# A fused encoder block: v's weight halves moved in the opening loads, and stores, transposes and a weight load reordered in the middle

### Which function is being tuned?

```python
xn = rms_norm(h, norm1_g)
z = einsum('bsd,de->bse', xn, w_in)          # 1024 -> 2048
y_a = gmlp_spatial_gating(z[..., :1024], ...)  # gelu; u * (W_s LN(v) + b), blocks of 128 positions
y_b = conformer_conv_module(z[..., 1024:], ...)# a * sigmoid(g); 31-tap causal depthwise conv; LN; silu
h = h + einsum('bse,ed->bsd', concatenate([y_a, y_b]), w_out)
hn = rms_norm(h, norm2_g)
h = h + einsum('bsf,fd->bsd', silu(hn @ w_gate) * (hn @ w_up), w_down)   # hidden 2816
y = rms_norm(h, final_norm_g)
```

### Which lines change?

At the beginning GpSimd issues the first half of v's weights at once, where before it waited for x's first tile, and the second half once x's third tile has landed; each later quarter of `w_in` is issued one inverse root later. TensorE transposes the second tile after the first half product of v. In the middle: the stores of the gated input are issued ahead of the transposes and of the next x tiles; the preparation of the spatial weights, the bias and the scaled x tiles take other places in VectorE's order, with ScalarE's squares to match; `stage_E2` runs by row tile and no longer by channel block; the bias product comes before the fourth `z_b`; and of the first portion's gate and up weights the third chunk is loaded and waited for by itself.

```diff
@@ sync_program
+            store_h(0, 2)
             transpose_tile(tile_of(4))
-            store_h(0, 2)
+            store_h(0, 3)
             transpose_tile(tile_of(5))
-            store_h(0, 3)
             transpose_tile(tile_of(6))
...
             for g in range(1, NG):
-                if g < NG - 1:
-                    for k in range(4):
-                        sp.wait_ge(s["a_sq1"], tile_of(4 * g + k) + 1)
-                        load_x(4 * g + 4 + k)
-                else:
+                if g == NG - 1:
...
                 store_h(g, 1)
+                if g < NG - 1:
+                    for k in range(4):
+                        sp.wait_ge(s["a_sq1"], tile_of(4 * g + k) + 1)
+                        load_x(4 * g + 4 + k)
                 load_hs(g, 0)
@@ load_gate_up
-                for lo, hi, done in ((0, HEAD, f"d_wa_{b}"), (HEAD, n, f"d_wb_{b}")):
+                parts = ((0, HEAD, f"d_wa_{b}"), (HEAD, n, f"d_wb_{b}"))
+                if p == 0:
+                    parts = (parts[0], (HEAD, HEAD + 1, "d_wm"), (HEAD + 1, n, "d_wb_0"))
+                for lo, hi, done in parts:
+                    if p == 0 and lo == HEAD:
+                        gp.wait_ge(s["d_hs1"], 64 * NG)
                     lo, hi = 1024 * lo, 1024 * hi
-                    if p == 0 and lo:
-                        gp.wait_ge(s["d_hs1"], 64 * NG)
@@ pool_program
+            load_win(0, 0, 2048, "d_wv0")
             gp.memset(half, -0.5).then_inc(s["g_half"], 1)
             gp.wait_ge(s["g_half"], 1)
-            gp.wait_ge(s["d_x0"], 16)
-            load_win(0, 0, 2048, "d_wv0")
             x_rsqrt(0)
+            x_rsqrt(1)
+            gp.wait_ge(s["d_x2"], 16)
             load_win(0, 2048, 4096, "d_wv1")
-            x_rsqrt(1)
+            x_rsqrt(2)
             load_win(1, 0, 4096, "d_wb0")
-            x_rsqrt(2)
+            x_rsqrt(3)
             load_win(2, 0, 4096, "d_wb1")
-            x_rsqrt(3)
+            x_rsqrt(4)
             load_win(3, 0, 4096, "d_wu")
-            x_rsqrt(4)
@@ stage_E2 (called once a group, before once for each k)
-            def stage_E2(g, k):
-                b, lo = E2_BANKS[k], 512 * (k % 2)
-                if k % 2 == 0:
-                    wait_bank(b)
+            def stage_E2(g):
+                wait_bank(*E2_BANKS)
                 for j in range(4):
                     pe.wait_ge(s["a_cn"], 4 * g + j + 1)
-                    ins = pe.transpose(out=bank16(b)[:, lo + 128 * j:lo + 128 * j + 128],
-                                       in_=cn[j][:, 128 * k:128 * k + 128], identity=identb[:])
-                ins.then_inc(s["p_E2"], 1)
-                held[b] = (s["a_si"], 4 * g + k + 1)
+                    for k in range(4):
+                        b, lo = E2_BANKS[k], 512 * (k % 2)
+                        ins = pe.transpose(out=bank16(b)[:, lo + 128 * j:lo + 128 * j + 128],
+                                           in_=cn[j][:, 128 * k:128 * k + 128], identity=identb[:])
+                        if j == 3:
+                            ins.then_inc(s["p_E2"], 1)
+                            held[b] = (s["a_si"], 4 * g + k + 1)
@@ gate_up
-                pe.wait_ge(s[f"d_wa_{b}" if c < HEAD else f"d_wb_{b}"], 32 * load_count(p))
+                if p == 0 and c == HEAD:
+                    pe.wait_ge(s["d_wm"], 32)
+                else:
+                    pe.wait_ge(s[f"d_wa_{b}" if c < HEAD else f"d_wb_{b}"], 32 * load_count(p))
@@ tensor_program
             transposes(0, 0)
+            z_v_half(0, 0)
             transposes(1, 1)
-            z_v_half(0, 0)
...
                         if k == 2:
                             z_halo()
+                        if k == 3:
+                            pe.wait_ge(s["v_ones"], 1)
+                            pe.wait_ge(s["v_wst"], 2)
+                            wait_bank(7)
+                            pe.matmul(bank(7), lhsT=ones, rhs=tmp, start=True, stop=True).then_inc(s["p_rs"], 1)
+                            held[7] = (s["v_bias"], 1)
                         z_b(0, k)
...
@@ scalar_program
-                            x_square(4)
                         tanh(glu_of(0, k), ZB_BANKS[k][0])
-                        if k == 2:
-                            x_square(5)
-                            x_square(6)
-                    x_square(7)
+                        if k >= 2:
+                            x_square(2 * k)
+                            x_square(2 * k + 1)
@@ vector_program
                 if i == 0:
+                    glu(glu_of(0, 1), ZB_BANKS[1][1])
                     dve.wait_ge(s["d_wst"], 16)
                     dve.memset(wstf[64:128, :, 0:64], 0.0).then_inc(s["v_wst"], 1)
                     dve.wait_ge(s["v_wst"], 1)
                     dve.tensor_copy(out=wsT[:], in_=wstf).then_inc(s["v_wst"], 1)
-                    glu(glu_of(0, 1), ZB_BANKS[1][1])
...
-                    xs_tile(4)
                     glu(glu_of(0, 2), ZB_BANKS[2][1])
-                    xs_tile(5)
-                    glu(glu_of(0, 3), ZB_BANKS[3][1])
...
                     ins.then_inc(s["v_bias"], 1)
-                    xs_tile(6)
+                    xs_tile(4)
+                    glu(glu_of(0, 3), ZB_BANKS[3][1])
+                    xs_tile(5)
...
                     gate_u(i, h)
-                    if i == 0 and h == 1:
-                        xs_tile(7)
+                    if i == 0 and h < 2:
+                        xs_tile(6 + h)
```

More of the change, by code:

```diff
@@ L37 @@
     "d_cpk", "d_g1", "d_xh", "d_x0", "d_x1", "d_x2", "d_x3", "d_wb0", "d_wb1", "d_wv0", "d_wv1", "d_wu", "d_wst", "d_bsb", "d_wout",
-    "d_g2", "d_g3", "d_wa_0", "d_wa_1", "d_wb_0", "d_wb_1", "d_wd_0", "d_wd_1", "d_hsth", "d_hst0", "d_hst1", "d_hst2", "d_hst3", "d_hs0", "d_hs1",
+    "d_g2", "d_g3", "d_wa_0", "d_wa_1", "d_wb_0", "d_wb_1", "d_wm", "d_wd_0", "d_wd_1", "d_hsth", "d_hst0", "d_hst1", "d_hst2", "d_hst3", "d_hs0", "d_hs1",
     "d_T0", "d_T1", "d_y0", "d_y1", "d_y2", "d_y3",
@@ L623, in tensor_program @@
                             z_halo()
-                        z_b(0, k)
[L626 to L630, removed]
+                        if k == 3:
[4 more added lines that the diff above has]
+                            held[7] = (s["v_bias"], 1)
+                        z_b(0, k)
                 else:
@@ L639, in tensor_program @@
                     z_b(i, 2)
-                    for k in range(4):
-                        stage_E2(g, k)
+                    stage_E2(g)
                     z_b(i, 3)
```

### Where does the old version spend its time?

The page is one execution under the profiler, slowest core; times in us unless marked ns, Lnnn a source line. Parts: engine busy times, 40 slices in busy tenths (PEclk is TensorE's granted clock), DMA queues, the critical chain, the costliest instruction groups (busy, mean ns, idle before and its releaser), DMA issues.

```text
span 726.4 us, 11047 instructions; the slowest of 8 cores (716.9 to 726.4 us)
## 1 busy us (share of the span) xinstructions
PE 686.4 (94%) x3630; PEld 318.9 (44%) x3694; DVE 312.6 (43%) x372; ACT 182.2 (25%) x297; POOL 90.7 (12%) x214
## 2 busy tenths in 40 slices
PE   3989989999999899999999999999999999999994
PEld 1534544544444444444444444444444444444441
DVE  2467266256445235532333233333333333335657
ACT  4332543553443142001100110110101010113233
POOL 2222223223202011010100000100010000001112
PEclk9999999999999999999999999999999999999999
DMA  8979975272169534294241000630005300002224
GB/s 189 177 218 188 195 149 145 59 144 58 46 107 168 96 46 93 52 159 89 53 85 38 1 1 0 116 59 1 1 2 114 59 1 0 1 1 83 92 113 176
DMA packets 50998, 61.26 MB, mean 84 GB/s; under 512 B 31969, under 2 KB 42337, under 8 KB 49794
## 3 DMA queue, kind: packets, MB, share of 16 engines
q1 hardware_dynamic: 46482, 36.97, 20.5%
q0 software_dynamic: 4464, 23.59, 18.5%
HBM read 66.29 MB, written 10.52 MB: 106 GB/s over the span
## 4 chain that ended last, share of the span: by engine, by line
PE 75%; DMA 13%; issue 4%; DVE 3%; POOL 2%; ACT 1%; SPq 1%; POOLq 0%; DVEq 0%; ACTq 0%
PE psall L565 40%; PE psall L578 20%; PE psall L550 6%; DMA h_scratch<-arena 3%; DMA arena<-bsb 2%; PE psall L495 2%; PE psall L450 2%; DMA arena<-w_in 2%; PE psall L508 2%; DMA arena<-h_scratch 2%; DMA arena<-w_up 2%; POOL arena L330 1%; DMA arena<-x 1%; PE psall L535 1%; DMA arena<-arena 1%
## 5 line engine op out<-in xcount | busy, mean ns | idle before, releaser
L565 PE MATMUL psall<-arena 128*128 128x512 bf16 x1379 | 318.2, 382 | 4.5 <-DMA arena<-w_up 2.5
L565 PEld LDWEIGHTS psall<-arena 128*128 128x128 bf16 x1408 | 138.4, 98 | 171.6 <-issue 8.4
L578 PE MATMUL psall<-arena 128*128 128x512 bf16 x690 | 163.5, 379 | 2.0 <-DVE arena L930 1.2
L924 DVE TENSOR_TENSOR arena<-arena,psall 128x512 bf16<-128x512 f32 x88 | 60.5, 688 | 199.4 <-PE psall L565 191.4
L930 DVE TENSOR_TENSOR arena<-arena,psall 128x1024 f32<-128x1024 f32 x80 | 97.6, 1221 | 87.9 <-PE psall L578 87.9
L759 ACT ACTIVATE arena<-psall 128x512 f32<-128x512 f32 x88 | 52.2, 594 | 331.3 <-PE psall L565 331.3
L578 PEld LDWEIGHTS psall<-arena 128*128 128x128 bf16 x704 | 68.7, 98 | 85.0 <-issue 2.7
L682 ACT ACTIVATE arena<-arena 128x1024 bf16<-128x1024 f32 (+1 forms) x49 | 51.8, 1056 | 104.3 <-DVE arena L930 47.1
L450 PE MATMUL psall<-arena 128*128 128x512 bf16 x248 | 57.6, 386 | 1.9 <-DVE arena L872 1.2
L326 POOL TENSOR_SCALAR arena<-arena 128x1 f32<-128x1 f32 (+1 forms) x81 | 21.6, 267 | 297.4 <-ACT arena L682 222.2
L550 PE MATMUL psall<-arena 128*128 128x512 bf16 x251 | 55.6, 379 | 0.3
(11 more groups left out here) (59 smaller groups left out, 280.8 us busy)
## 6 DMA issues: line engine op xcount, KB each, us to landing
arena<-h_scratch SPq DMA_DIRECT2D x32, 270.0 KB, 6.7
arena<-x SPq DMA_DIRECT2D x16, 512.0 KB, 13.0
y<-arena SPq DMA_DIRECT2D x16, 512.0 KB, 2.6
arena<-w_gate POOLq DMA_DIRECT2D x8, 512.0 KB, 8.3
arena<-w_up POOLq DMA_DIRECT2D x8, 512.0 KB, 11.2
arena<-w_in POOLq DMA_DIRECT2D x3, 1024.0 KB, 18.5
arena<-w_down POOLq DMA_DIRECT2D x3, 1024.0 KB, 7.6
arena<-w_down POOLq DMA_DIRECT2D x2, 1280.0 KB, 18.0
```

The source lines that it names most:

```text
L565: ins = pe.matmul(bank(bk), lhsT=wt[:, 1024 * c + 128 * dc:1024 * c + 128 * dc + 128], rhs=hnT[g][:, dc, :], start=(dc == 0), stop=(dc == 7))
L578: ins = pe.matmul(bank(bk + hf), lhsT=actT[ui % 2][:, c, 128 * j:128 * j + 128], rhs=wdb[p % 2][:, 1024 * c + 512 * hf:1024 * c + 512 * hf ...
L924: dve.tensor_tensor(out=actT[ui % 2][:, c, :], in0=sl[m % 2], in1=bank(PU_BANKS[m % 2]), op=ALU.mult).then_inc(s["v_act"], 1)
```

### How fast was the old version?

| | |
|---|---|
| time, median of 3 runs | 727.2 us (726.51 to 728.12) |
| profiled execution, its own time | 727.98 us |
| its span on the slowest core (core 0) | 726.4 us; the 8 cores 716.9 to 726.4 us |
| granted TensorE clock, by core | 0.991 to 0.997 |
| busy: TensorE, VectorE, ScalarE, GpSimd | 686.4, 312.6, 182.2, 90.7 us |
| chain that ended last: TensorE, DMA, issue, VectorE | 75%, 13%, 4%, 3% of the span |
| DMA busy tenths, first 8 of 40 slices of 18.2 us | 8 9 7 9 9 7 5 2 |

### What did the forecast say?

Transfers were taken to bound the touched stretch until about 27 us, TensorE after. 0.5 us from the start plus 7.8 from the middle less about 1 gave 7.3 us: 727.2 - 7.3 = 719.9 us, range 715.8 to 725.0.

### What happened to the run time?

The kernel now needs 0.56% less time.

The changed kernel takes 723.9 us (median of 6 runs, 722.9 to 725.55) against 727.8 us before (6 runs, 726.5 to 729.1): ratio 0.9944, 95% interval 0.993 to 0.9958, or 4.1 us less. The forecast was 7.3 us less.

A forecast was written before the change was run, and what follows sets the result against it.

The forecast's parts named there:

- the beginning: Until about 27 us: issuing v's first half at once fills idle transfer time in the first 6 us; 0.5 us won.
- the middle: Six waits of TensorE, 12.0 us together, of which the moves should return 7.8 us.
- the wait for x's third tile: At the beginning, v's second half waits for this tile; counted against the early first half, without its own size.
- The way to the other side: Early weights delay x's first tile and the 26.5 us landing by 5 us, later x tiles delay products by 4; 729 us.
- The bias moved forward: In the middle, this move should return 1 us of a 1.4 us wait of TensorE.
- The other terms of the middle: Gated products return 3 us, transposes by row tile 1.5, split up-weights 1.5, convolution input stored earlier 0.8.
- The waits on the gated product: TensorE's 2.7 and 1.2 us waits, no longer queued behind spatial weights and x loads; 3 us returned.
- on the up weights: TensorE's 2.5 us wait; splitting the up-weights should return 1.5 us.
- the one on the normalised convolution: TensorE's 2.6 us wait; ordering the transposes by row tile should return 1.5 us.
- The loss of 1 us to later x tiles: About 1 us taken off the gain for new waits of the later x tiles.

### Why the direction was right and the size too large

**The main cause of the outcome.** Two parts work against each other. The reordered middle, with the old beginning, was measured at 718.1 us, ratio 0.9877, or 8.9 us less; the new beginning, with the old middle, at 730.8 us, ratio 1.0049, or 3.6 us more. Together they made 4.1 us less. The forecast had 7.3 less, as it put the beginning at 0.5 us won. That 723.9 us lies inside the forecast's range (715.8 to 725.0) is in part luck: the beginning came out 4 to 5 us worse than forecast and the middle about 2 us better.

**The beginning, forecast at 0.5 us won and between 2 lost and 2 won, was the step that failed: it lost 3.6 us alone, 4.9 in the changed kernel.** Its sum said that the same bytes must land in any order, so that only idle transfer time in the first 6 us could be won. The early half hardly filled that time: the DMA share there was 0.63 on the median core, where it had been 0.58. And the sum gave no price to transfers that are issued too late to keep the DMA engines busy. The second half of v's weights was issued at 15.3 us instead of 7.6 on the median core, with all later quarters behind it. Between 12 and 17 us the share fell from 1.04 to 0.56 on the slowest cores, (1.04 - 0.56) x 5 = 2.4 us of transfer time; the first quarter of the convolution branch landed at 29.1 us and no longer at 25.8. With the later loads issued again where they were before, the first half still at once and TensorE's new order kept, the share was 1.03 and the time 718.3 us, 5.2 us under the changed kernel. So the later issue is the loss, and issuing the first half early neither wins nor loses what these runs can tell (718.3 against 718.1 us with the old beginning).

The forecast named the wait for x's third tile as the price of this part, but that is not what held the issue up. GpSimd on the slowest core of the changed kernel (timeline: start us, us, what; in brackets its idle time before):

```profile
14.72 0.19 POOL L326 TENSOR_SCALAR arena<-arena 128x1 f32<-128x1 f32 x1 [6.76 <-ACT arena L689]
15.06 0.55 POOL L330 TENSOR_TENSOR arena<-arena 128x1 f32<-128x1 f32 x1
15.57 0.58 POOL L378 DMA_DIRECT2D arena<-w_in  x1
```

It stood 6.8 us for ScalarE's square of x's second tile, formed the inverse root and issued the load at once; the third tile had landed at 14.9 us, before the root was done. On one of the eight cores alone did it wait for that tile, 0.3 us. What empties the transfers is the place of the load behind the second tile's inverse root, and that tile lands at 13.0 us beside the early half instead of 9.3.

**The way to the other side had the right wait and the wrong culprit.** The forecast feared that x's first tile would be held up and the convolution branch's first quarter would then land 5 us later; it landed 3.3 us later. The first tile was not held up: ScalarE began on it at 5.5 us in both. The small constants behind it were, ready at 11.5 us instead of 6.8, and so was x's second tile, landed at 13.0 instead of 9.3, so that TensorE's first transposes waited 6.7 us (3.0 before; medians of the eight cores). The Trainium skill says under "DMA: Bandwidth & Descriptors", in "Queues, rings and completion order", that each DMA engine takes turns between the queue rows that have work for it; the trace agrees in so far as the constants, issued at 1.9 us in both kernels, landed 4.7 us later beside the early weights.

**How the lag became time: the bias rows.** A later first product of the convolution branch does not set the end. With the later loads back in their old places it came at 31.0 us, later than the changed kernel's 29.4, and the kernel was still 5.2 us faster. What matters more is the bias rows of the spatial product, which SyncE issues behind the landing of that first quarter and behind x's next four tiles: 19.28 us from issue to landing on the chain. VectorE formed the bias at 51.0 us (47.7 before). With the rows issued ahead of those x tiles it formed it at 44.6 us, and the time fell to 718.6 us, ratio 0.9878, 4.8 us under the changed kernel, with the hole in the transfers left in. The 4.9, 5.2 and 4.8 us that the old beginning, the old places of the later loads and the early rows return all bring the bias forward, so they should not simply be added; but no run combined them, and with the old beginning alone TensorE still waited 2.9 to 4.9 us for the bias, so early rows may return a part on top.

**The bias moved forward, forecast at 1 us won, did not win and probably lost.** VectorE works in order. Ahead of the fourth gated product and of two scaled x tiles, the bias made it stand 6.7 us for rows that had not landed, with that work undone, and TensorE's wait in front of the third spatial product of the first group, which needs the bias formed, grew from 1.4 to 3.9 us (1.4 to 2.4 on the eight cores before; 3.5 to 4.4 on seven of them after, 1.0 on the eighth). With VectorE's bias put back behind them, and nothing else, the wait was 1.3 to 2.1 us and the ratio 0.9911 instead of 0.9944, 2.4 us less; the two intervals still overlap from 0.9930 to 0.9937.

**The other terms of the middle were too small.** The forecast gave the middle 7.8 us less 1 for new waits; it measured 8.9 even with the misplaced bias. How its 8.9 us divide among the moves was measured for the third weight chunk and the bias only. The waits on the gated product (2.7 and 1.2 us) and on the up weights (2.5) are gone entirely, and the one on the normalised convolution fell from 2.6 to 0.8. The forecast read these on one core, but the slowest core counts, and it is not always the same: from the first feed-forward product to the last output product the eight cores took 32.7 to 38.8 us before and 31.0 to 31.1 after. With the third gate and up chunk loaded with the others again, two cores went back to 37.2 and 37.9 us, the slowest waited 4.5 us for the up weights, and the ratio was 0.9972 instead of 0.9944 (the two intervals overlap from 0.9949 to 0.9958). The loss of 1 us to later x tiles was of the right sign and also too small: TensorE's wait on transposed tiles went from 0.7 to 1.1 us on the eight cores before to 0.8 to 5.4 after, median 2.8. That this comes from x's loads now standing behind the stores was read from the waits only; no run undid it alone.

### What carries over to other kernels?

When the opening is limited by transfers, an issue that waits for a landing is a hole in the making, whether it waits itself or stands behind other work of its engine that does: look at the DMA share stage by stage, and treat every such issue as bytes moved later for everything behind it. On an engine that works in order, do not move an operation ahead of other ready work without checking that its own inputs have landed by then; the small transfer that it needs belongs ahead of large ones that nobody yet waits for. Size a wait on all cores, since the slowest one sets the time and a median core may not show the wait at all.

### What was not expected of the hardware?

A wait of TensorE can cost more than its length. Products of the same size before and after the 3.9 us wait, on the slowest core of the changed kernel (timeline: start us, us, what):

```profile
50.71 1.89 PE L498 MATMUL psall<-arena 128*128 128x512 bf16 x8
...
56.48 0.67 PE L488 MATMUL psall<-arena 128*128 128x128 bf16 x4 [3.87 <-DVE arena L901]
...
57.16 3.01 PE L498 MATMUL psall<-arena 128*128 128x512 bf16 x8
```

Eight products took 3.01 us instead of 1.89, and the mean granted clock from 47 to 62 us was 0.89 where it was 1.00 from 44 to 47 and from 62 to 70 us: part of the stretch ran at 1.2 GHz and not at 2.4. That is 1.1 us on top of 3.9 for these products alone. Not every wait does this: behind the 1.2 us in front of the bias product, at 44 us on the same core, the clock stayed at 1.00. The kernel before paid the same at the up weights: after its 2.5 us wait on core 0 the stage from 245 to 255 us was granted 0.83,

```profile
245.00:255.00 10.00, 10.00 (x47) 5.17 (x47) 3.79 (x8) 1.37 (x2) 1.74 (x5) 0.83 0.10 18
```

and on core 3 of the changed kernel, without the wait, 1.00. The Trainium skill's "TensorE: Matmul & The Clock Gate", in "Part 1: The HAM clock gate", gives these two rates and ties them to how busy the engine has been; the rows here agree, with 0.89 and 0.83 behind the two long waits and 1.00 without one.
